# Modulation weights as f32 in eight pieces on SyncE's queue, with the v weights requested after the sixth

## The edit

The two slices for shift and scale are loaded as f32, without a cast, in four pieces of 256 columns each, on SyncE's queue: the first four ahead of the tokens' tile 0, the other four ahead of tile 2. The first slice lies in the space of `adaW`, the second in that of `V`, which is written later. The 128 products are made in f32, against an f32 copy of the SiLU, and each pair of blocks waits for its own piece; the transposes of the first group come after the first eight blocks. GpSimd asks for the v weights after the sixth piece has landed and the tiles 0 and 1 have their norms, and for the first slices of the head weights later than before. The third slice of `ada_w` (the gate) is loaded as before.

```diff
+        csf = ystg[:, 768:800].bitcast(F32)
+        adaF = [adaW[:, :].bitcast(F32), V[:, :].bitcast(F32)]
...
+        def load_ada(e, sl, c):
+            o = sl * 1024 + c * 256
+            e.dma_start(out=k3(adaF[sl], 1024)[:, :, c * 256:(c + 1) * 256], in_=adawv[:, :, o:o + 256]).then_inc(d_ada[4 * sl + c], 16)
+
         def sync_program(e):
...
             for t in range(18):
+                if t in (0, 2):
+                    for c in range(4):
+                        load_ada(e, t // 2, c)
...
                 if t == 4:
-                    e.wait_ge(d_ada[1], 16)
+                    e.wait_ge(d_ada[7], 16)
...
         def pool_program(e):
-            for sl in range(2):
-                e.dma_start(out=k3(adaW[:], 2048)[:, :, sl * 1024:(sl + 1) * 1024], in_=adawv[:, :, sl * 1024:(sl + 1) * 1024]).then_inc(d_ada[sl], 16)
-            e.dma_start(out=k3(W16[:], 1024), in_=winv[:, :, 3072:4096]).then_inc(d_wv, 16)
-            load_slice(e, 0, 0, d_rx)
...
             for t in range(6):
+                if t == 2:
+                    e.wait_ge(d_ada[5], 16)
+                    e.dma_start(out=k3(W16[:], 1024), in_=winv[:, :, 3072:4096]).then_inc(d_wv, 16)
                 pool_rstd(e, t)
             e.dma_start(out=wsTb[:], in_=wsT_d[:, :]).then_inc(d_ws, 16)
+            load_slice(e, 0, 0, d_rx)
             load_slice(e, 1, 2048, d_ru)
...
             e.activation(out=csbf, in_=par[:, P_CT:P_CT + 16], func=AF.Silu).then_inc(a_cs)
+            e.activation(out=csf, in_=par[:, P_CT:P_CT + 16], func=AF.Silu).then_inc(a_cs)
...
         def pe_program(e):
+            e.wait_ge(a_cs, 2)
             e.wait_ge(g_ident, 1)
-            pe_tr(e, 0)
-            e.wait_ge(a_cs, 1)
             for fc in range(16):
-                if fc % 8 == 0:
-                    e.wait_ge(d_ada[fc // 8], 16)
+                if fc == 8:
+                    pe_tr(e, 0)
+                if fc % 2 == 0:
+                    e.wait_ge(d_ada[fc // 2], 16)
                 for k in range(8):
-                    i = e.matmul(ps[:, 7 * 512 + fc * 2:7 * 512 + fc * 2 + 2], lhsT=adaW[:, k * 2048 + fc * 128:k * 2048 + (fc + 1) * 128],
-                                 rhs=csbf[:, 2 * k:2 * k + 2], start=(k == 0), stop=(k == 7), skip_group_check=True)
+                    i = e.matmul(ps[:, 7 * 512 + fc * 2:7 * 512 + fc * 2 + 2], lhsT=adaF[fc // 8][:, k * 1024 + (fc % 8) * 128:k * 1024 + (fc % 8 + 1) * 128],
+                                 rhs=csf[:, 2 * k:2 * k + 2], start=(k == 0), stop=(k == 7), skip_group_check=True)
             i.then_inc(p_mod)
```

More of the change, by code:

```diff
@@ L124, in build_nc @@
         d_xin = [sem("d_xin%d" % i) for i in range(6)]
-        d_ada = [sem("d_ada%d" % i) for i in range(3)]
+        d_ada = [sem("d_ada%d" % i) for i in range(9)]
         d_wv, d_ws, d_rx, d_ru, d_rgb, d_rga = [sem(n) for n in ("d_wv", "d_ws", "d_rx", "d_ru", "d_rgb", "d_rga")]
@@ L248, in pool_program @@
             for t in range(6):
+                if t == 2:
+                    e.wait_ge(d_ada[5], 16)
+                    e.dma_start(out=k3(W16[:], 1024), in_=winv[:, :, 3072:4096]).then_inc(d_wv, 16)
                 pool_rstd(e, t)
             e.dma_start(out=wsTb[:], in_=wsT_d[:, :]).then_inc(d_ws, 16)
+            load_slice(e, 0, 0, d_rx)
             load_slice(e, 1, 2048, d_ru)
             e.wait_ge(p_mod, 1)
-            e.dma_start(out=k3(adaW[:, 0:8192], 1024), in_=adawv[:, :, 2048:3072]).then_inc(d_ada[2], 16)
+            e.dma_start(out=k3(adaW[:, 0:8192], 1024), in_=adawv[:, :, 2048:3072]).then_inc(d_ada[8], 16)
             for g in range(1, 9):
@@ L817, in pe_program @@
             c = pe_free(e, "gx", 0, 0)
-            e.wait_ge(d_ada[2], 16)
+            e.wait_ge(d_ada[8], 16)
             e.wait_ge(v_csb, 8)
```

## What the kernel has to compute

```python
def ada_mod(cond, w, b):
    m = jax.nn.silu(cond) @ w + b            # w: 1024 x 3072
    return jnp.split(m, 3, axis=-1)          # shift, scale, gate

def project(h, shift, scale, norm_g, w_in):
    hn = rmsnorm(h, norm_g) * (1.0 + scale) + shift
    return hn @ w_in                         # w_in: 1024 x 5120

sh_x, sc_x, g_x = ada_mod(c[:, None, :], ada_w[layer], ada_b[layer])
sh_c, sc_c, g_c = ada_mod(c_ctx[None, None, :], ada_w[layer], ada_b[layer])
zc = project(ctx, sh_c, sc_c, norm_g[layer], w_in[layer][:, :ctx_cols])
zx = project(x, sh_x, sc_x, norm_g[layer], w_in[layer])
xa_x, ga_x, u_x, v_x, gb_x = split_proj(zx)
# a two-way gated linear recurrence on xa, a gated mixing of chunks on u and v,
# then the output projection:
x_new = x + g_x * mixer_out(y_l.astype(x.dtype), ga_x, y_s, gb_x, w_out[layer])
x = rmsnorm(x_new, final_g)
```

## Where the time went without the edit

| what | value |
| --- | --- |
| time, median of 3 runs | 752.43 us (752.13 to 753.3) |
| the profiled execution | 752.69 us |
| its span on the slowest core (core 3) | 751.2 us; other cores from 746.8 us |
| TensorE products, busy | 508.9 us (68%) |
| VectorE, busy | 474.8 us (63%) |
| ScalarE, busy | 392.9 us (52%) |
| data moved by the core's DMA engines | 54.83 MB |
| HBM read, written | 66.14 MB, 10.49 MB |

### Its profile

How to read it: one execution, slowest core, us unless ns; L and a number is a source line. 1 busy time by engine, 2 the same in 40 slices (tenths; PEclk the granted TensorE clock), 3 DMA queues, 4 the chain that set the end, 5 groups by cost and what they waited for, 6 DMA issues and landing times.

```text
span 751.2 us, 7523 instructions; the slowest of 8 cores (746.8 to 751.2 us)
## 1 busy us (share of the span) xinstructions
PE 508.9 (68%) x2498; PEld 242.1 (32%) x2498; DVE 474.8 (63%) x449; ACT 392.9 (52%) x389; POOL 73.5 (10%) x108
## 2 busy tenths in 40 slices
PE   1225999997875875765876866856862099998820
PEld 0123555443323323322323323323320044443300
DVE  1113899723958858957957967867869803544544
ACT  2215665238577678577678678677679301111111
POOL 3002332200100100100100100100000000000000
PEclk9996999998888988997988988997986599999975
DMA  8999951131321321312312312421019802334342
GB/s 146 183 207 244 207 101 10 32 37 17 27 22 15 32 18 14 35 14 43 35 15 42 36 14 43 36 18 38 1 57 169 166 1 66 131 117 163 113 140 112
DMA packets 54150, 54.83 MB, mean 73 GB/s; under 512 B 40032, under 2 KB 40032, under 8 KB 54112
## 3 DMA queue, kind: packets, MB, share of 16 engines
q0 software_dynamic: 43888, 22.29, 26.1%
q1 hardware_dynamic: 10224, 32.06, 12.5%
HBM read 66.14 MB, written 10.49 MB: 102 GB/s over the span
## 4 chain that ended last, share of the span: by engine, by line
PE 30%; DVE 24%; DMA 16%; issue 15%; ACT 11%; another core or an unknown queue 1%; POOL 1%; DVEq 1%; ACTq 0%; POOLq 0%; SPq 0%
PE ps L726 9%; PE ps L716 7%; PE ps L706 7%; DMA adaW<-ada_w 6%; DMA out<-wr 5%; DMA xmT<-w_out 5%; DVE xc L467 4%; PE ps L769 4%; DVE ti L500 4%; DVE ti L480 3%; DVE wr L688 3%; DVE wr L677 3%; ACT a L364 2%; ACT tr L367 2%; DVE ti L486 2%
## 5 line engine op out<-in xcount | busy, mean ns | idle before, releaser
L726 PE MATMUL ps<-xmT,wr 128*128 128x512 bf16 x768 | 187.7, 404 | 58.0 <-ACT sp L333 38.6
L726 PEld LDWEIGHTS ps<-xmT,wr 128*128 128x128 bf16 x768 | 77.0, 102 | 166.0 <-issue 89.3
L716 PE MATMUL ps<-xmT,wr 128*128 128x388 bf16 x384 | 82.3, 379 | 40.4 <-DVE V L529 30.0
L467 DVE SCALAR_TENSOR_TENSOR xc<-ps,par,xc 128x770 f32<-128x770 f32 x72 | 73.4, 1019 | 36.5 <-ACT xc L309 31.4
L457 ACT ACTIVATE gub<-wr 128x1024 f32<-128x1024 f32 x16 | 16.9, 1057 | 138.0 <-DVE wr L680 138.0
L769 PE MATMUL ps<-xmT,V 128*128 128x512 bf16 x256 | 62.1, 387 | 25.0 <-DMA xmT<-w_out 20.2
L716 PEld LDWEIGHTS ps<-xmT,wr 128*128 128x128 bf16 x384 | 41.2, 111 | 80.4 <-issue 62.9
L355 ACT ACTIVATE ti<-ps,der 128x1024 f32<-128x1024 f32 (+1 forms) x48 | 42.2, 901 | 47.1 <-PE ps L759 47.1
L677 DVE TENSOR_TENSOR wr<-ps,W 128x1024 f32<-128x1024 f32 x16 | 19.6, 1224 | 70.1 <-DMA out<-wr 43.6
L517 DVE TENSOR_TENSOR gub<-gub,sp 128x1024 f32<-128x1024 f32 x16 | 19.5, 1222 | 66.7 <-ACT sp L333 66.7
L706 PE MATMUL ps<-W,xmT 128*128 128x512 bf16 x256 | 57.7, 383 | 1.1 <-DVE Bt L574 0.7
(11 more groups left out here) (90 smaller groups left out, 689.8 us busy)
## 6 DMA issues: line engine op xcount, KB each, us to landing
xin<-x SPq DMA_DIRECT2D x16, 512.0 KB, 12.4
wr<-w_in POOLq DMA_DIRECT2D x32, 256.0 KB, 5.6
gub<-x SPq DMA_DIRECT2D x16, 512.0 KB, 4.0
out<-wr SPq DMA_DIRECT2D x16, 512.0 KB, 2.9
adaW<-ada_w POOLq DMA_DIRECT2D x3, 2048.0 KB, 34.2
xmT<-w_out POOLq DMA_DIRECT2D x2, 2048.0 KB, 29.6
W<-w_in POOLq DMA_DIRECT2D x1, 2048.0 KB, 61.4
yspill<-ystg SPq DMA_DIRECT2D x4, 512.0 KB, 2.6
```

Source lines behind the costliest of these rows:

```text
L467: e.scalar_tensor_tensor(out=xc, in0=src[:, :, tp:tp + 385], scalar=par[:, P_CW + h * 4 + tp:P_CW + h * 4 + tp + 1], in1=xc, op0=ALU.mult, ...
L716: m = e.matmul(pslice(c + b * 512, 388), lhsT=wr[:, k * 128:(k + 1) * 128], rhs=xmT[:, k * XP + o:k * XP + o + 388], start=(k == 0), stop= ...
L726: m = e.matmul(pslice(c + b * 512, 512), lhsT=wr[:, slot * 1024 + k * 128:slot * 1024 + (k + 1) * 128], rhs=xmT[:, k * XP + o:k * XP + o + ...
```

## Expected

It took transfers before the v products to bound the kernel where the change acts: about 8 us of transfer time saved, less later tiles and dearer products, left 7 to 8 us, giving 745 us, between 736 and 755.

## On the chip

Run time went up by 2.0%.

The changed kernel takes 770.6 us (median of 4 runs, 761.01 to 772.87) beside 752.58 us; the ratio is 1.0196, 95% interval 1.0103 to 1.0289. It is slower, by 14.8 us by the ratio and 18.0 us by the medians. In two of the later groups of runs TensorE's granted clock fell on some cores, in the kernel before as well; the times measured there are given, and no verdict rests on them.

What follows compares the result with a forecast made beforehand.

Steps and rivals of the forecast that it cites:

- the start of that row reaches the end nearly whole: Transposes and v products, starting at about 65 us: whatever brings their start forward should shorten the kernel by nearly as much.
- the way to the other side: Strongest slower case: 128 f32 products cost 59 us, modulation ends near 66 us, kernel about 766 us; slower 0.13.
- the dearer products: Modulation on TensorE: the last piece's 16 f32 products take 2 to 4 us instead of 1.9 us.
- about 8 us of transfer time won in front of the v weights: Loads before the v weights: 12 us less by queue prices, nothing at 71 ns per packet; about 8 us estimated between.
- the prices of the whole span: Queue costs over 751.2 us: casting 8.8 us per MB, SyncE's queue 2.9; so 37 us removed, 25 us added.
- the wait of before: Before the change, TensorE waits 11.24 us more for the v weights after the modulation weights land at 42.36 us.
- tiles 2 and 3 queue behind the pieces: SyncE's queue: these token tiles now come after all eight pieces, which eats part of the lead; no separate size given.

## Review

### Why the prediction was wrong

The main cause: the 128 products of the modulation in f32 take TensorE 54.6 us instead of 3.7 us. They begin when the first piece lands, at 10.4 us, and with one group of transposes between them end at 68.5 us, long after the last piece and after the v weights (57.9 us). The row of transposes and v products, which ran from 64.4 to 66.5 us before the change, runs from 73.7 to 78.6 us. With the same loads and the same weights read as bf16 halves the kernel took 760.92 us beside 754.43 us of before, so about 10 of the 15 to 18 us go with the f32 products (a ratio of 1.0196 against 1.0063). With the order of SyncE's queue changed as well, the row started at 65.5 to 66.6 us with bf16 halves and at 73.9 to 78.8 us with f32 products: there the products alone make a difference of 8 to 12 us.

- Right: that the start of that row reaches the end nearly whole. With the loads of before and TensorE held by repeated products, the row started 22 to 24 us later, and the kernel took 26 us more (783.88 us beside 754.43 us, ratio 1.0351).
- Right as a mechanism, but given too little weight (a chance of 0.13 for slower): the way to the other side, f32 products at twice the spacing of the transposes, 59 us for the 128, the modulation at 66 us, the kernel at 766 us. Measured were 54.6 us, 68.5 us and 770.6 us.
- The step that failed first: the dearer products were priced by the last piece alone, at 2 to 4 us for its 16 products. The price came from the f32 transposes (some 230 ns apart), which are one instruction each; an f32 product is two instructions of 214 ns. Sixteen cost 6.9 us, against about 3 us between two pieces. So the last piece's products were not what had to be counted: the sum over all eight pieces was, 54.6 us, since TensorE could no longer keep up with them.
- The step that failed behind it: about 8 us of transfer time won in front of the v weights. With bf16 halves and the changed order nothing is won: 756.05 us beside 753.78 us, ratio 1.0035 (0.9994 to 1.0076), and the row starts at 65.5 to 66.6 us. The forecast took the prices of the whole span: 8.8 us per MB for casting, 37 us less, and 2.9 us per MB for SyncE's queue, 25 us more. Up to 65 us the casting queue took 7.1 us per MB before the change and SyncE's queue 3.4 us per MB with bf16 halves and the changed order; 30 us less and 27 us more leave 3 us, and none of it reached the row. And the wait of before was shifted, not shortened: the v weights, asked for at 32 to 35 us, share full DMA engines with the tiles and take 23 to 33 us, where the whole span's price would give 18 us (an estimate, 2.1 MB at 8.8 us per MB).
- Said, but not priced: that tiles 2 and 3 queue behind the pieces. The tiles that mattered were 4 and 5, behind two biases of 512 KB as well: they landed at 65.9 and 67.3 us with bf16 halves in the changed kernel's own order, and held that kernel's row to 69.0 to 71.9 us, about 5 us later than before. In the changed kernel the f32 products cover this, as the new order on the queue did not move its row (73.9 to 78.9 us).
- Not seen at all: the slowest core lost more than the start. In the changed kernel's profile two neighbouring cores, 0 and 1, needed 3.7 us for a store of an output tile instead of 2.9 us, which cost core 1 9.4 us more over the stage than core 2. The median span grew by 11.9 us, the slowest by 18.7 us. The Trainium skill ("HBM Reference", Specifications) states that the two cores of a domain share its bandwidth; that the slow stores come on two neighbours fits it, but no run tried the cause, and it stays open. It isn't the f32 products' own: it came in kernels with bf16 products too, on cores 2 and 3 where TensorE was held. Nor do single cores fall behind in each execution or in the changed kernel alone: the changed kernel's shortest, 761.01 us, has no core above 759.5 us, and the kernel before had one of 761.25 us with cores 6 and 7 at 759.7 and 758.5 us and none of the others above 751.0 us. So how much of the 15 to 18 us is due to this differs from execution to execution.

### What to carry to other kernels

Before a product changes its type, count its instructions and price them from a row of the same kind of product; a transpose of the same type is no such row, and where pieces arrive one by one, the time of all of them on the engine counts, not that of the last. Where the DMA engines are full up to the start of a stage, as they were here, taking bytes from one queue to another or reordering them moved the wait from one tensor to the next; price such a step by the engine time that the stretch before the start takes in total, at the rate of that stretch and not of the whole span. On eight cores the time is that of the slowest, so a median span beside it shows what the kernel lost on every core and what single cores lost on top.

### What the runs showed of the hardware

An f32 product of 128x128 weights by 2 columns took 429 ns where bf16 took 29 ns, 14.8 times as much. This is a price of the early part of the kernel: there 16 f32 transposes took 3.64 us, and 1.75 us from 90 us on, on the slowest core. The granted clock does not tell the two paces apart; it was 1.00 in both. TensorE alone, core 0 of the changed kernel (window and length, busy and count, granted clock, DMA share, GB/s):

```profile
35.00:40.00 5.00, 5.00 (x28) 1.00 1.04 226
40.00:41.00 1.00, 1.00 (x11) 1.00 1.07 218
40.00:45.00 5.00, 5.00 (x38) 0.78 1.03 166
45.00:50.00 5.00, 5.00 (x25) 0.50 1.07 153
```

From 10 to 35 us it had issued 25 or 26 instructions of the products per 5 us at a granted clock of 1.00; then comes a short faster stretch of some 11 per us, still at 1.00, and after it, behind transposes and products without a gap, the grant falls to 0.50 (1.2 of 2.4 GHz) and the count is 25 again. Cores on which this happened finished the second slice in 24.0 to 24.4 us, the others in 27.1 us: the cores with the lower mean clock were the earlier ones.

TensorE, given some 830 bf16 products in a row, stopped for 3.7 to 3.9 us after each block of about 127 on the slowest core while the DMA engines were busy (a share of 1.02 to 1.06 from 45 to 65 us), and for 0.4 us or less from 71 us on, where their share was 0.03 or less; no row shows what it waited for.
